# Conditioning sums of the second block moved from TensorE to VectorE and GpSimd

### Which function is being tuned?

```python
def second_block(x, c, w_ada, b_ada, ...):
    mod = jax.nn.silu(c) @ w_ada[l] + b_ada[l]            # 1024 -> 6 * 1024
    sh1, sc1, g1, sh2, sc2, g2 = jnp.split(mod[:, None, :], 6, axis=-1)
    hn = (_rms(x, norm1_g[l]) * (1 + sc1) + sh1).astype(x.dtype)
    y = _mixer(hn, w_in[l], ...)                          # hn @ w_in, attention, linear memory
    x = x + g1 * (y.astype(x.dtype) @ w_out[l])
    hn = (_rms(x, norm2_g[l]) * (1 + sc2) + sh2).astype(x.dtype)
    gate, up = jnp.split(hn @ w_gate_up[l], 2, axis=-1)
    x = x + g2 * ((jax.nn.silu(gate) * up) @ w_down[l])
```

### What was edited?

Of the twelve chunks of g1, sh2 and sc2, eight are multiplied by c and added up row by row by VectorE and four by GpSimd. TensorE then only sums over the 128 partitions: for g1 with a matrix of ones, which also spreads it, for sh2 and sc2 with one-column products, which also turn them. The projection chunks 0 and 1 are loaded first after the experts, and a later projection chunk after every two w_ada chunks. The sum of g1 is placed after projection chunk 3 instead of 2. The four chunks of g2 stay on TensorE.

```diff
+AFTER = ("in2", "in2", "ada", "ada", "in2", "ada", "ada", "in2", "ada", "ada", "in2", "ada", "ada", "in2", "ada", "ada",
+         "in2", "ada", "ada", *("in2",) * 7)
...
+        gate_shift, scale_sum = qk_flat[:, 2048:4096], gfin[:, :]
...
-                if n >= SLOTS:
+                if n - SLOTS in DVE_CHUNKS[8:]:
+                    sp.wait_ge(sig["pool_sums"], 4 * (DVE_CHUNKS.index(n - SLOTS) - 7) - 1)
+                elif n - SLOTS in DVE_CHUNKS:
+                    sp.wait_ge(sig["ada_kept"], 3 + DVE_CHUNKS.index(n - SLOTS))
+                elif n >= SLOTS:
                     sp.wait_ge(chunk_used, used_before(n))
...
 # TensorE
-            for i in range(8, 13):
-                ada(i)
...
+            def sum_gate(banks):
+                pe.wait_ge(sig["ada_kept"], 2 + 8)
+                for h, b in enumerate(banks):
+                    mm = pe.matmul(bank(b), ones, gate_shift[:, h * 512:(h + 1) * 512], start=True, stop=True)
+                mm.then_inc(sig["bcast_done"], 1)
+            def sum_columns(b, at, part):
+                for k in range(KD):
+                    mm = pe.matmul(bank(b)[:, at + k:at + k + 1], part[:, k * P:(k + 1) * P], ones[:, 0:1],
                                    start=True, stop=True)
+                return mm
...
             for c in range(R_GATES):
                 for t in range(NT):
                     in2(c, t)
-                if c == 0:
-                    ada(13)
-                    ada(14)
-                    ada(15)
-                if c == 1:
-                    turn_mod(1, 7)
-                if c == 2:
-                    pe.wait_ge(sig["mod_cols"], 2)
-                    spread(1, 0, (6, 7))
+                if c == 3:
+                    sum_gate((6, 7))
+                    sum_columns(0, 0, gate_shift[:, D:2 * D]).then_inc(sig["mod_turned"], 1)
             pe.wait_ge(sig["bcast_kept"], 1)
             turn_soft(0, 6)
             turn_soft(1, 7)
             in2(6, 0)
-            ada(16)
-            ada(17)
...
             in2(8, 1)
-            ada(18)
-            ada(19)
             turn_probs(0)
...
                 if j == 1:
-                    turn_mod(2, 3)
+                    pe.wait_ge(sig["pool_sums"], SCALE_STEPS)
+                    sum_columns(3, 0, scale_sum).then_inc(sig["mod_turned"], 1)
...
 # GpSimd
+            pool.wait_ge(sig["moe_done"], NT)
+            for i in range(16, 20):
+                n, k = ADA_AT[i], ADA_CHUNKS[i][1]
+                pool.wait_ge(landed[slot_of(n)], 16 * LANDINGS[n])
+                for p in range(2):
+                    w, c = slot(n)[:, p * D:(p + 1) * D], c_rep[:, k + p, 0:1]
+                    if k + p == 0:
+                        do.step(g.tensor_scalar(scale_sum, w, c, None, ALU.mult))
+                    else:
+                        do.step(g.tensor_scalar(w, w, c, None, ALU.mult))
+                        do.step(g.tensor_tensor(scale_sum, w, scale_sum, ALU.add))
...
 # VectorE, after the normalised rows
-            keep_ada(2)
+            def add_ada(i):
+                n = ADA_AT[i]
+                g, k = ADA_CHUNKS[i]
+                dve.wait_ge(landed[slot_of(n)], 16 * LANDINGS[n])
+                w, c, dst = slot(n), c_rep[:, k, 0:1], gate_shift
+                if k == 0:
+                    do.tell(v.tensor_scalar(dst, w, c, None, ALU.mult), "ada_kept")
+                    do.step(v.tensor_tensor(dst[0:1, 0:D], dst[0:1, 0:D], gate_bias, ALU.add))
+                else:
+                    do.tell(v.scalar_tensor_tensor(out=dst, in0=w, scalar=c, in1=dst, op0=ALU.mult, op1=ALU.add),
+                            "ada_kept")
+            for i in range(8, 16):
+                add_ada(i)
             do.step(v.memset(conv_x[:, :, 0:3], 0.0))
-            keep_mod(1, 7)
...
-            keep_ada(4)
             conv_channel(1)
-            keep_mod(2, 3)
-            do.step(v.tensor_tensor(modc[:, 32:40], modc[:, 32:40], modc[:, 40:48], ALU.add))
+            dve.wait_ge(sig["mod_turned"], 3)
+            do.tell(v.tensor_tensor(modc[:, 32:40], bank(3)[:, 0:8], vcol[:, a + 8:a + 16], ALU.add), "mod_cols")
             norm_gain(1, 32, "norm2_g_2")
             pair_probs(1)
```

More of the change, by code:

```diff
@@ L99 @@
 PAIRS = D_FF // CW
-ADA_SEGMENTS = (0, 6, 8, 16, 18, 20, 24)
-ADA_BANK = (7, 7, 0, 1, 3, 5)
+ADA_SEGMENTS = (0, 6, 8, 20, 24)
+ADA_BANK = (7, 7, None, 5)
 N_IN1 = 0
@@ L111 @@
 N_AFTER = N_MOE + EXPERTS * SLOTS
-N_IN2 = N_AFTER + 5
+AFTER = ("in2", "in2", "ada", "ada", "in2", "ada", "ada", "in2", "ada", "ada", "in2", "ada", "ada", "in2", "ada", "ada",
+         "in2", "ada", "ada", *("in2",) * 7)
 HALF_E = SLOTS // 2
@@ L115 @@
 TURN = 3
-N_OUT2 = N_IN2 + len(IN2_CHUNKS) + 7
+N_OUT2 = N_AFTER + len(AFTER)
 N_GU2 = N_OUT2 + 4 + 4
@@ L123, with used @@
 ADA_AT = [N_QB - 2, N_QB - 1, *range(N_KVB + 1, N_OUT1), *range(N_OUT1B + 2, N_MOE),
-          *range(N_AFTER, N_IN2), *(N_IN2 + i for i in (1, 2, 3, 9, 10, 14, 15)), *range(N_OUT2 + 4, N_GU2)]
+          *(N_AFTER + i for i, what in enumerate(AFTER) if what == "ada"), *range(N_OUT2 + 4, N_GU2)]
 ADA_OF = dict(zip(ADA_AT, ADA_CHUNKS))
+IN2_AT = [N_AFTER + i for i, what in enumerate(AFTER) if what == "in2"]
+ADA_DVE = range(8, 20)
+DVE_CHUNKS = [ADA_AT[i] for i in ADA_DVE]
+assert len(IN2_AT) == N_CH and len(ADA_AT) == len(ADA_CHUNKS)
+def used(n):
+    return n - sum(c < n for c in DVE_CHUNKS)
 def n_in2(c):
-    return N_IN2 + c + (c >= 1) + 2 * sum(c >= first for first in (1, R_GATES, 9))
+    return IN2_AT[c]
 IN2_OF = {n_in2(c): c for c in range(N_CH)}
@@ L171, in used_before @@
         return n - SLOTS - HALF_E + 1
-    return n - SLOTS + 1
+    return used(n - SLOTS + 1)
 VEC_ROWS = {}
@@ L178 @@
                   ("g_out_pool", 4), ("norm1_g_2", 8), ("norm2_g_2", 8), ("g_out_attn", 4), ("ml_conv_w_2", 16), ("ml_conv_b_2", 4), ("ml_h_g_2", 2),
-                  ("fox_q_g_2", 1), ("fox_k_g_2", 1), ("moba_q_g_2", 1), ("moba_k_g_2", 1)):
+                  ("fox_q_g_2", 1), ("fox_k_g_2", 1), ("moba_q_g_2", 1), ("moba_k_g_2", 1), ("b_ada_2", 16)):
     VEC_ROWS[_name] = (_at, _n)
@@ L377, in two_blocks @@
         qk_flat, rows_flat = (x_[:, :, :].rearrange("p a b -> p (a b)") for x_ in (qk, rows))
+        gate_shift, scale_sum = qk_flat[:, 2048:4096], gfin[:, :]
+        gate_bias = mod[0:1, 1:3, :].rearrange("o g n -> o (g n)")
         gu_diff = [(qk_flat[:, 0:1024], qk_flat[:, 1024:2048], qk_flat[:, 2048:3072]),
@@ L436, in two_blocks @@
         SEVEN_TAIL = 3
-        SEVEN_POOL, SEVEN_STEPS = 2, 9
+        SEVEN_POOL, SEVEN_STEPS, SCALE_STEPS = 2, 9, 15
         def in2_bank(c):
@@ L597, in _ @@
                     load_small(vec[at:at + 1, HD:P], src, "vec2_in")
+                elif name == "b_ada_2":
+                    load_small(vec[at:at + n, :], src[0][3 * D:5 * D].rearrange("(k p) -> k p", p=P), "vec2_in")
                 elif name == "ml_conv_w_2":
@@ L606, in _ @@
                     for j in range(4):
-                        load_small(mod[32 * j:32 * j + 1, 0:2, :],
-                              ins["b_ada_2"][0][0:4 * D].rearrange("(g j n) -> j g n", g=2, j=4)[j:j + 1], "bada_in")
+                        load_small(mod[32 * j:32 * j + 1, 0, :],
+                              ins["b_ada_2"][0][0:2 * D].rearrange("(j n) -> j n", j=4)[j:j + 1], "bada_in")
+                    load_small(gate_bias, ins["b_ada_2"][:, 2 * D:3 * D], "bada_in")
                     for j in range(2):
-                        load_small(mod[32 * j:32 * j + 1, 2:4, :],
-                              ins["b_ada_2"][0][4 * D:6 * D].rearrange("(g j n) -> j g n", g=2, j=2)[j:j + 1], "bada_in")
+                        load_small(mod[32 * j:32 * j + 1, 3, :],
+                              ins["b_ada_2"][0][5 * D:6 * D].rearrange("(j n) -> j n", j=2)[j:j + 1], "bada_in")
                 if n == SLOTS + 2:
@@ L958, in turn_mod @@
             def turn_mod(g, b):
-                pe.wait_ge(sig["ada_kept"], (2, 3, 5)[g])
+                pe.wait_ge(sig["ada_kept"], 2)
                 for q in range(4):
@@ L1181, in in2 @@
                     mm.then_inc(chunk_used, 1)
[L1183 to L1186, removed]
+            def sum_gate(banks):
[6 more added lines that the diff above has]
+                    mm = pe.matmul(bank(b)[:, at + k:at + k + 1], part[:, k * P:(k + 1) * P], ones[:, 0:1],
                                    start=True, stop=True)
-                mm.then_inc(sig["bcast_done"], 1)
+                return mm
             def spread_halves(g, banks):
@@ L1338, in _ @@
             turn_conv()
-            pe.wait_ge(sig["ada_kept"], 4)
+            pe.wait_ge(sig["mod_cols"], 2)
             pair_scores(0)
             in2(8, 1)
-            ada(18)
-            ada(19)
             turn_probs(0)
@@ L1464, in _ @@
                     if (j, m) == (0, 1):
-                        pe.wait_ge(sig["ada_kept"], 6)
+                        pe.wait_ge(sig["ada_kept"], 2 + 8 + 1)
```

(29 more changed lines are left out.)

### What did one profiled run look like?

The page is one execution under the profiler, slowest core; times in us unless marked ns, Lnnn a source line. Parts: engine busy times, 40 slices in busy tenths (PEclk is TensorE's granted clock), DMA queues, the critical chain, the costliest instruction groups (busy, mean ns, idle before and its releaser), DMA issues.

```text
span 1425.4 us, 17726 instructions
## 1 busy us (share of the span) xinstructions
PE 1385.9 (97%) x7026; PEld 720.9 (51%) x7026; DVE 473.7 (33%) x1090; ACT 257.5 (18%) x477; POOL 20.3 (1%) x22
## 2 busy tenths in 40 slices
PE   8999999999999999999999999999999999999999
PEld 4655444444444443344333433334378774888843
DVE  4767112111211211121111211111133764867696
ACT  3542101111110111011101101011122443211100
POOL 0000000000000000000000000000000000003200
PEclk9999999999999999999999999999999999999999
DMA  9989999999999999999999999999999423744400
GB/s 276 405 345 370 415 428 427 427 428 428 427 429 429 429 428 429 429 428 428 428 431 428 428 428 431 428 427 427 422 382 322 170 89 111 244 160 162 154 26 29
DMA packets 80976, 496.39 MB, mean 348 GB/s; under 512 B 6281, under 2 KB 43862, under 8 KB 53314
## 3 DMA queue, kind: packets, MB, share of 16 engines
q1 hardware_dynamic: 80324, 494.70, 85.4%
q10 hardware_dynamic: 606, 1.06, 0.2%
HBM read 494.68 MB, written 1.05 MB: 348 GB/s over the span
## 4 chain that ended last, share of the span: by engine, by line
PE 74%; DMA 23%; DVE 2%; issue 0%; ACT 0%; SPq 0%; DVEq 0%; ACTq 0%
PE PS L1034 19%; DMA ring<-in_w_gate_up_dram 16%; PE PS L1060 12%; PE PS L1430 9%; PE PS L1019 6%; DMA qk<-in_w_gate_up_dram 5%; PE PS L1178 5%; PE PS L1473 5%; PE PS L1069 3%; PE PS L1302 2%; PE PS L859 2%; DMA ring<-in_w_in_dram 2%; PE PS L750 1%; PE PS L1046 1%; PE PS L729 1%; PE PS L741 1%
## 5 line engine op out<-in xcount | busy, mean ns | idle before, releaser
L1034 PE MATMUL PS<-ring,store 128*64 128x512 f32 x1360 | 300.9, 594 | 14.1 <-DMA ring<-in_w_gate_up_dram 13.6
L2315 DVE TENSOR_SCALAR store<-PS 128x512 f32<-128x512 f32 x32 | 22.1, 691 | 622.7 <-PE PS L1034 622.7
L1034 PEld LDWEIGHTS PS<-ring,store 128*64 128x64 f32 x1360 | 93.7, 137 | 208.4 <-issue 171.5
L1060 PE MATMUL PS<-ring,store 128*64 128x512 f32 x704 | 154.8, 592 | 0.0
L1019 PE MATMUL PS<-store,rows 128*128 128x64 f32 x1024 | 121.4, 272 | 0.2 <-DVE store L2292 0.2
L1019 PEld LDWEIGHTS PS<-store,rows 128*128 128x128 f32 x1024 | 119.7, 192 | 1.1 <-issue 1.1
L1683 ACT ACTIVATE store<-store 128x512 f32<-128x512 f32 x32 | 20.1, 630 | 450.5 <-DVE store L2315 450.5
L1060 PEld LDWEIGHTS PS<-ring,store 128*64 128x64 f32 x704 | 49.3, 137 | 90.8 <-issue 89.1
L1178 PE MATMUL PS<-ring,xc 128*128 128x240 f32 (+1 forms) x448 | 93.9, 366 | 0.3 <-DMA ring<-in_w_in_dram 0.2
L1178 PEld LDWEIGHTS PS<-ring,xc 128*128 128x128 f32 x448 | 83.6, 190 | 6.8 <-DMA ring<-in_w_in_dram 1.1
L1034 PE MATMUL PS<-qk,store 128*64 128x512 f32 x336 | 75.9, 593 | 6.1 <-DMA qk<-in_w_gate_up_dram 6.1
(11 more groups left out here) (436 smaller groups left out, 1461.2 us busy)
## 6 DMA issues: line engine op xcount, KB each, us to landing
ring<-in_w_gate_up_dram SPq DMA_DIRECT2D x82, 2048.0 KB, 35.0
ring<-in_w_down_dram SPq DMA_DIRECT2D x43, 2048.0 KB, 37.2
qk<-in_w_gate_up_dram SPq DMA_DIRECT2D x20, 2048.0 KB, 37.5
ring<-in_w_gate_up_dram SPq DMA_DIRECT2D x28, 1024.0 KB, 5.2
ring<-in_w_ada_dram SPq DMA_DIRECT2D x24, 1024.0 KB, 16.2
store<-in_w_gate_up_dram SPq DMA_DIRECT2D x11, 2048.0 KB, 34.9
xc<-in_w_down_dram SPq DMA_DIRECT2D x10, 2048.0 KB, 36.4
store<-in_w_down_dram SPq DMA_DIRECT2D x10, 2048.0 KB, 37.8
```

What stands on the lines that cost most here:

```text
L1034: mm = pe.matmul(bank(b)[CAP * h:CAP * (h + 1), :], xg[:, k, :], w[:, b * FE + h * 512:b * FE + (h + 1) * 512], start=False, stop=(k == KD ...
L1060: mm = pe.matmul(bank(3)[CAP * h:CAP * (h + 1), :], lhs, w[:, (f % 2) * D + h * 512:(f % 2) * D + (h + 1) * 512], start=False, stop=(f == 7))
L2315: v.tensor_scalar(g_min, bank(0), LIMIT, None, ALU.min).then_inc(clipped, 1)
```

### How long did it take before?

| | |
|---|---|
| measured time, median of 3 (range) | 1425.93 us (1425.28 to 1427.16) |
| profiled execution: its time, its span | 1427.24 us, 1425.4 us |
| TensorE busy | 1385.9 us, 97% of the span |
| VectorE, ScalarE, GpSimd busy | 473.7, 257.5, 20.3 us |
| TensorE from 1060 to 1130 us, from 1130 to 1140 us | busy 100%, 8.99 of 10 us |
| three chunk sums on TensorE (L729 x24) from 1031.8 us | 2.78 us |
| four transposes of `turn_mod` at 1057.3 us, on the chain | 0.44 us |
| GpSimd, 128x512 sum of two tiles, from 1296.45 us and at 1303.07 us | 2.13 us, 1.28 us |

### Did it help?

Run time stayed within half a per cent, up by 0.29%.

The changed kernel took 1431.12 us (median of 6, 1429.95 to 1433.08) against 1426.24 us of the kernel before on the same chip: ratio 1.0029, 95% interval 1.0019 to 1.0039. By the medians it is 4.9 us slower, by the ratio 4.1.

What follows compares the result with a forecast made beforehand. It took TensorE's work, busy almost without a break, plus one projection-chunk wait as the bound. Gains of 3.5 us up to the first scores became 3.0 after the last pair, less 0.6 of wait: 2.4 gained, 1423.5 us, range 1420.5 to 1427.5.

Steps and rivals of the forecast that it cites:

- contention was priced for the eight new passes alone: VectorE's passes before the gate sum: one or two stretched by 1.9 us each beside GpSimd, against 2 us of slack.
- The way to the slower side that it named: At the gate sum: GpSimd's chunk lands some 8 us sooner, five passes stretch, TensorE stands about 7 us; 1430 us.
- the first five chunk sums: On TensorE while the rows are normalised: taking them off was counted as no gain.
- 1.85 us for taking the first two scale chunks' sums, at 1089.4 us, off TensorE: Ahead of the first scores: removing this pair of sums from TensorE gains 1.85 us.
- the last pair: Last two chunk sums, where VectorE's probabilities end soon after: about 0.8 us gained, against 1.3 us more for column products.
- Projection chunk 1 loaded early: Second projection chunk on TensorE: loaded second, it can start at 1047.6 instead of 1050.55 us; 2.95 us gained.
- the turn dropped: On TensorE before the first scores: one turn of four transposes goes, 0.45 us gained.
- the column products paid: On TensorE before the first scores: eight one-column products, priced as sixteen transposing records, lose 1.75 us.
- 1.65 us for the stretch to the first turn: From the last expert product to the first turn of heads on TensorE: 1.65 us gained.
- the 0.6 us that it took off for a wait at the sum of the gate: TensorE at the gate sum: 0.6 us lost waiting for VectorE passes stretched by GpSimd.

### Why was the prediction wrong?

The prediction said 2.4 us gained, 1423.5 us, with a range to 1427.5. The kernel became 4.9 us slower.

**Main cause: for 43 us GpSimd's work on its four chunks stretched VectorE's operations, and TensorE waited behind VectorE and ScalarE.** With GpSimd's steps cut from 1024 to 8 columns, which leaves out nearly all of the scale sums, and all else as changed, the same 39 operations of VectorE took 12.5 us instead of 25.1, and the ratio to the kernel before fell from 1.0029 to 0.9993, by 5.1 us; with the four chunks summed by TensorE again, nothing left out, it fell to 1.0002. Between the first turn of heads (a group of transposes on TensorE) and the turn ahead of the first scores the changed kernel took 25.19 us, the kernel before 20.41, the one with 8 columns 20.25. Of the 4.9 us between 25.19 and 20.25, 2.9 are longer waits (1.51 and 0.66 for VectorE, and 2.38 for ScalarE where it is 1.61 with 8 columns) and 1.7 the half clock after the longest of them (1.12 and 4.65 us for two groups that take 0.66 and 3.41).

**The step that failed: contention was priced for the eight new passes alone.** The prediction had read, in the kernel before, a VectorE operation going from 1.23 to 2.17 us beside GpSimd. It asked only whether one or two of the passes would be stretched and make TensorE wait at the gate sum. That wait never came: seven of the passes took 16.68 us, against 16.67 with GpSimd's steps cut to 8 columns, and ended at 1066.3, and TensorE came at 1068.7. But GpSimd worked on to 1107.4, and all that VectorE does for the heads, the gates and the biases lies in that time. The smallest operations could lose most for their size: one on 128x8 numbers, begun 0.18 us behind a GpSimd sum, went from 0.17 to 2.20 us, others went to about 1 us, and some were not held at all. The 128x2048 scaling of a w_out chunk went from 2.29 to 4.33. The way to the slower side that it named, at 1430 us, came near the measured time by luck: it put the wait at the sum of the gate, where there was none.

**The second step that failed: the first five chunk sums were counted for nothing.** The prediction's reason was that they run while the rows are normalised. They were not on the path, but they were what TensorE did while the rows were normalised. Without them it stood 6.96 us, the granted clock fell to 0.50 (1.2 GHz) and stayed there to about 1044 us: the 16 transposing records took 3.65 instead of 1.94 us and the first four projection chunks 27.33 instead of 26.16. With products into an unused bank in the same place the clock stayed at 1.00 and the stretch up to the first turn took 53.49 instead of 56.02 us. By the ratios this was worth 2.1 us with GpSimd's work in place, where the intervals overlap, 2.4 with GpSimd's steps on 8 columns (0.9993 to 0.9976) and 2.6 with the four chunks back on TensorE (1.0002 to 0.9984). The Trainium skill, page "TensorE: Matmul & The Clock Gate", part 1, has the rule: the clock is gated by recent activity and has these two levels. The trace agrees on both: 0.50 after the pause of 6.96 us, 1.00 with products in its place.

**A term that was too large: 1.85 us for taking the first two scale chunks' sums, at 1089.4 us, off TensorE.** It gained 0.16: from the first turn of heads to the turn ahead of the first scores it took 20.25 us without these sums and with GpSimd's steps on 8 columns, against 20.41 with the sums on TensorE. TensorE's next instruction needs ScalarE's copy of the turned heads, which comes after two table loads, and without the sums TensorE waits 1.61 us there. The removed sums had stood in a hole. For the last pair the prediction had counted such a hole in: 0.8 us gained, against 1.3 us more for the column products than for the turn. In its place TensorE waits 1.04 us, and the stage after the scores' turn takes 104.67 us without the pair and 104.55 with it. So in the profiles taking the four scale chunks off TensorE gained next to nothing up to the second feed-forward part, even with GpSimd's work out of the way; by the ratios it was 1.1 us with TensorE kept busy (0.9984 to 0.9976), within the intervals.

**What held.** Projection chunk 1 loaded early, the turn dropped, the column products paid: the prediction had 1.65 us for the stretch to the first turn, and with the clock kept up it is 1.81 (55.30 to 53.49). The column products cost 1.7 us (1.75 predicted). The forecast of 2.4 us in sum is about what the kernel with both causes removed shows (3.4 us with most of GpSimd's sums left out, 2.3 with its four chunks summed by TensorE), but partly by chance: of the 1.85 us only 0.16 was there, and neither were the 0.6 us that it took off for a wait at the sum of the gate.

### What carries over to other kernels?

Work given to GpSimd can be paid by any VectorE operation that runs beside it, not only by those that the change adds: list what VectorE does until GpSimd is done, and whether TensorE waits for it. Work on TensorE that is off the path may still fill a hole or keep the clock up; before removing it, look at what TensorE would do next, and what that waits for. If a pause of several microseconds ahead of a dense stretch is left, products into an unused bank can keep the clock up: here they took no time from the path and gave about 2.5 us, as long as no later wait lost it again.

### What was not expected of the hardware?

GpSimd took 2.85 us for a product of 128x1024 numbers with one column of scalars, longer than for a sum of two such tiles (2.36). It was as long (2.87) at 1091.27 us, where VectorE was idle from 1091.42 on. VectorE does such a product in 0.75 us.

Not every small VectorE operation waited: a chain of them at 0.18 us each ran through from 1075.7 to 1077.6 us, inside the span of a GpSimd product that began at 1074.51, after one that had been held to 0.98 us. But a scaling of 128x12 numbers, begun at 1098.49 us, 1.82 us into another GpSimd product, was held to that product's end: it ended at 1099.54, the product at 1099.52. So a GpSimd product does not hold up every VectorE operation over its whole span; which ones it holds up and when, no run took apart.

A pause of 1.6 us (for ScalarE, at 1090 us) left the clock at 1.00 in the profile of the kernel with GpSimd's steps cut to 8 columns, and one of 1.58 us at 1180 us brought it down in that of the kernel before (0.60 over the next 4 us). In the changed kernel the pause at that place, again 1.58 us, left it at 1.00: the same pause can go either way.
